# Dense stages in two token groups, with the first block's expert rows gathered beside the second group

### What is the reference?

```python
# x: 512 tokens x 2048, float32; one layer
a = rmsnorm(h, norm_mix_g)
z = a @ w_in                                   # 2048 x 7424: conv GLU | q | k | v | gates
y_conv = conformer_conv(zc, ...)               # GLU, causal depthwise conv of 31 taps, LayerNorm, silu, @ w_conv_out
y_attn = banded_sink_attention(q, k, v) @ w_attn_out   # chunks of 64 tokens see themselves and the chunk before
h = h + (g_conv * y_conv + g_attn * y_attn) @ w_out
xn = rmsnorm(h, norm_ffn_g)
q = (xn @ w_q).reshape(B, T, 8, 2, 128)        # 8 heads, two half keys each
s = einsum("bthpd,hpnd->bthpn", q, sub_keys)   # 128 sub keys per half
s1, i1 = top_k(s[..., 0, :], 16); s2, i2 = top_k(s[..., 1, :], 16)
top_s, pos = top_k(s1[:, None] + s2[None, :], 16)      # 16 of 256 per head
idx = i1 * 128 + i2 (at pos); gates = softmax(top_s)
# per token 8*16 = 128 experts of 16384; tables of 2048-element float32 rows
hid = einsum("tkd,td->tk", u_tab[idx], xn)
h = h + einsum("tk,tkd->td", gelu(hid) * gates, v_tab[idx])
return rmsnorm(h, final_norm_g)
```

### What does the change do?

Tokens are split into two groups: block 0 (128 tokens), and blocks 1 to 3 (384 tokens). Each group runs all dense stages with all 106 weight units, so the units are loaded twice, into four buffers of fp32 without a split; a product is one plain fp32 matmul. All products of the dense stages use PSUM banks 0 to 3; banks 4 to 7 hold the normed input of the experts and later their sum. Block 0's working buffers lie in the ring, which has seven slots in place of eight. While the second group's dense stages run, the rows of block 0 are gathered; VectorE handles all of that block's `peer_u` and `peer_v` rows. The order of VectorE's program is laid out in Python with a clock that assumes a duration for each operation: rows and conv taps are put in until the next dense operation is due. From block 1 on TensorE takes every fourth `peer_v` row as before. GpSimd takes its offsets directly from `idx`, and waits for one head's 16 indices at a time. All programs are unrolled.

```diff
-T = 512
-TB = T // P
+TB = 4
-RING = 8
-ROUNDS = HK // RING
+NW = 4
+RING = 7
+GROUPS = ((0,), (1, 2, 3))
...
+        raw = sb("raw", [P, NW, UK, UC])
+        xy = PS[:, 4:8, :].rearrange("p b t -> p (b t)")
+        y_pe = PS[:, 0:4, :].rearrange("p b t -> p (b t)")
...
+        def on_pe(m, n):
+            return m > 0 and n % VP == VP - 1
...
-            def unit(n, slot, bank, start, stop, k0, acts=None, parts_before=None):
-                pe.wait_ge(lo_done, n)
-                        for j, (w, a) in enumerate(((Wh, hi[k]), (Wl, hi[k]), (Wh, lo[k]))):
-                            ins = pe.matmul(PS[:, bank + b, :], w[:, slot, k, b * P:(b + 1) * P], a,
...
+            def unit(g, i, bank, tag, acts, start, stop, at_visit=None):
+                n = g.unit0 + i
+                s = n % NW
+                pe.wait_ge(w_loaded[s], 16 * (n // NW + 1))
+                for b in range(2):
+                    if start:
+                        claim(bank + b, (*tag, b))
+                    for k in range(UK):
+                        ins = pe.matmul(PS[:, bank + b, 0:g.t], raw[:, s, k, b * P:(b + 1) * P], acts[k],
+                                        start=start and k == 0, stop=stop and k == UK - 1)
...
+            input_T(g1)
+            dense(g1)
+            dense(g2)
...
+            def u_row(m, n):
+                s, before = row_slot(m, 0, n)
+                v.wait_ge(gathered[s], 16 * (before + 1))
+                v.scalar_tensor_tensor(out=ring[:, s, :], in0=ring[:, s, :], scalar=1.0, in1=xy, op0=ALU.mult, op1=ALU.mult,
+                                       accum_out=hid[:, n:n + 1]).then_inc(slot_used[s], 1)
...
+            def until(t):
+                nonlocal turns
+                while clock < t:
+                    turns += 1
+                    if (turns % 5 and step_taps()) or step_rows() or step_taps():
+                        continue
+                    break
...
+            input_T(g1)
+            dense(g1)
+            rows = all_rows()
+            dense(g2)
+            here = ("end",)
+            while ended < 0:
+                step_rows()
...
+            for m in range(TB):
+                for part, table in enumerate((peer_u, peer_v)):
+                    for n in range(HK):
+                        if part == 0 and n % TOPK == 0:
+                            pool.wait_ge(idx_ready, PH * m + n // TOPK + 1)
+                        s, before = row_slot(m, part, n)
+                        if before:
+                            pool.wait_ge(slot_used[s], before)
+                        elif s == 4:
+                            pool.wait_ge(ranked, 1)
+                        pool.indirect_dma_start(ring[:, s, :], None, table[0],
+                                                bass.IndirectOffsetOnAxis(idx[:, m, n:n + 1], 0)).then_inc(gathered[s], 16)
...
+            for n in range(2 * UNITS):
+                i = n - UNITS
+                unit(n)
```

More of the change, by code:

```diff
@@ L20 @@
 from contextlib import ExitStack
+from dataclasses import dataclass, field
 import numpy as np
@@ L47 @@
 K0 = Q0 + QDIM
-V0 = K0 + NKV * HD
-G0 = V0 + NKV * HD
+G0 = K0 + 2 * NKV * HD
 CHUNK = 64
@@ L108, with __post_init__, stat @@
-_count_banks()
+GROUPS = ((0,), (1, 2, 3))
+U_KV, U_Q, U_GLU, U_A, U_B, U_OUT, U_PQ, UNITS = 0, 2, 10, 26, 50, 74, 90, 106
+MIX_ORDER = [("gate", 0)] + [s for it in range(1, 8) for s in (("gate", it), ("branch", it - 1))] + [("branch", 7)]
+QK_V, PT_V, PV_V, PER_V = 0, 2, 4, 5
+@dataclass
+class Group:
+    n: int
+    blocks: tuple
+    xs: object = None
+    aT: object = None
+    h: object = None
+    qT: object = None
+    OT: object = None
+    uT: object = None
+    kvT: object = None
+    glusig: object = None
+    Sc: object = None
+    PT: object = None
+    acc: object = None
+    sig: object = None
+    mu: object = None
+    rstd: object = None
+    sq: object = None
+    mixT: object = None
+    xnT: object = None
+    skraw: object = None
+    skT: object = None
+    qchunk: object = None
+    sc: object = None
+    bestv: object = None
+    besti: object = None
+    topv: object = None
+    topi: object = None
+    xjunk: object = None
+    hjunk: object = None
+    xbank: int = 0
+    nb: int = field(init=False)
+    t: int = field(init=False)
+    t0: int = field(init=False)
+    unit0: int = field(init=False)
+    heads0: int = field(init=False)
+    visits: int = field(init=False)
+    unit_us: float = field(init=False)
+    def __post_init__(self):
+        self.nb = len(self.blocks)
+        self.t = self.nb * P
+        self.t0 = self.blocks[0] * P
+        self.unit0 = UNITS * self.n
+        self.heads0 = 4 * self.blocks[0]
+        self.visits = 2 if self.nb == 1 else 4
+        self.unit_us = 32 * (self.t / 1200 + 0.004)
+    def stat(self, at, n=None):
+        return 40 * self.n + at, 40 * self.n + at + (self.nb if n is None else n)
@@ new lines, in unit_source @@
+def unit_source(i):
+    if i < U_Q:
+        return "w_in", (i - U_KV) % 2 * UK, K0
+    if i < U_GLU:
+        j = i - U_Q
+        return "w_in", j % 2 * UK, Q0 + j // 2 * UC
+    if i < U_A:
+        j = i - U_GLU
+        return "w_in", j % 2 * UK, j // 4 * UC + (CONV if j % 4 < 2 else 0)
+    if i < U_OUT:
+        branch, j = divmod(i - U_A, U_B - U_A)
+        for what, it in MIX_ORDER:
+            if what == "gate":
+                if j < 2:
+                    return "w_in", j * UK, G0 + (D if branch == 0 else 0) + it * UC
+                j -= 2
+            else:
+                if j < 1:
+                    return ("w_attn_out", "w_conv_out")[branch], 0, it * UC
+                j -= 1
+    if i < U_PQ:
+        j = i - U_OUT
+        return "w_out", j % 2 * UK, j // 2 * UC
+    j = i - U_PQ
+    return "peer_w_q", j % 2 * UK, j // 2 * UC
@@ L111, in build, with visit, visits_of @@
+def visit(g, w):
+    i, r = divmod(w, PER_V)
+    n = 4 * g.nb
+    if r == QK_V and i < n:
+        return "qk", i
+    if r == PT_V and 1 <= i <= n:
+        return "pt", i - 1
+    if r == PV_V and 1 <= i <= n:
+        return "pv", i - 1
+    return None
+def visits_of(g):
+    return max(16 * g.visits, PER_V * (4 * g.nb) + PV_V + 1)
 def build(nc, x, norm_mix_g, w_in, conv_dw_w, conv_dw_b, conv_ln_g, conv_ln_b, w_conv_out, attn_sinks,
@@ L136, in build @@
[L136 to L140, removed]
+        kT = sb("kT", [P, NKV, TB * P])
+        vtok = sb("vtok", [P, TB, P])
+        H0 = sb("H0", [P, D])
+        top0 = sb("top0", [P, 2, 2 * PH * TOPK])
+        idx = sb("idx", [P, TB, HK], U32)
+        pick = sb("pick", [P, 2, TOPK, TOPK])
+        cand = sb("cand", [P, TOPK, TOPK])
+        cand2 = sb("cand2", [P, TOPK * TOPK])
@@ new lines, in build @@
+        tops = sb("tops", [P, PH, TOPK])
+        sumv = sb("sumv", [P, TOPK])
+        sumi = sb("sumi", [P, TOPK], U32)
+        sump = sb("sump", [P, 2, TOPK], U32)
+        sumf = sb("sumf", [P, 2, TOPK])
+        isel = sb("isel", [P, 2, TOPK])
+        rs = sb("rs", [P, 2, PH])
+        gates = sb("gates", [P, HK])
+        hid = sb("hid", [P, HK])
+        hact = sb("hact", [P, HK])
+        raw = sb("raw", [P, NW, UK, UC])
+        A = sb("A", [P, 3 * D])
+        B = sb("B", [P, 3 * D])
@@ new lines, in build, with cut @@
+        O = sb("O", [P, 8 * 3 * P])
+        U = sb("U", [P, CC * (3 * P + PAD)])
+        M = sb("M", [P, 10 * 3 * P])
+        ring = sb("ring", [P, RING, D])
+        PS = ctx.enter_context(nc.psum_tensor("PS", [P, 8, 512], F32))
+        def cut(t, at, *dims):
+            n = int(np.prod(dims))
+            flat = t[:, at:at + n]
+            if len(dims) == 1:
+                return flat
+            names = "abcd"[:len(dims)]
+            spec = " ".join(names)
+            return flat.rearrange(f"p ({spec}) -> p {spec}", **{c: d for c, d in zip(names[1:], dims[1:])})
@@ new lines, in build @@
+        slot = [ring[:, s, :] for s in range(RING)]
+        t1, t3 = P, 3 * P
+        g1 = Group(0, GROUPS[0], xbank=0,
+                   xs=cut(slot[0], 0, 1, D), aT=cut(slot[4], 0, KD, t1), h=cut(H0, 0, 1, D),
+                   qT=cut(slot[0], 0, 8, t1), OT=cut(slot[2], 1024, 8, t1), Sc=cut(slot[1], 0, 2, HG, 2 * P),
+                   PT=cut(slot[2], 0, HG, 2, P), uT=cut(slot[3], 0, CC, t1 + PAD), kvT=cut(slot[3], 1280, 2, t1),
+                   glusig=cut(slot[3], 1536, 2, t1), acc=cut(slot[3], 1792, 2, t1), sig=cut(slot[6], 0, 4, t1),
+                   mu=cut(slot[6], 512, t1), rstd=cut(slot[6], 640, t1), sq=cut(slot[6], 768, 2, t1),
+                   mixT=cut(slot[0], 0, KD, t1), xnT=cut(slot[4], 0, KD, t1), skraw=cut(M, 0, 16, P),
+                   skT=cut(slot[5], 0, 16, NK), qchunk=cut(slot[6], 0, 4, t1), sc=cut(slot[6], 1024, 1, NK),
+                   bestv=cut(slot[6], 1152, 1, TOPK), besti=cut(slot[6], 1168, 1, TOPK).bitcast(U32),
+                   topv=cut(top0[:, 0, :], 0, 1, 2 * PH, TOPK), topi=cut(top0[:, 1, :], 0, 1, 2 * PH, TOPK),
```

(284 more changed lines are left out.)

1642 lines of the change are left out of this document (680 added, 962 removed).

### Where does the old version spend its time?

How to read it: one execution, slowest core, us unless ns; L and a number is a source line. 1 busy time by engine, 2 the same in 40 slices (tenths; PEclk the granted TensorE clock), 3 DMA queues, 4 the chain that set the end, 5 groups by cost and what they waited for, 6 DMA issues and landing times.

```text
span 3926.7 us, 27049 instructions
## 1 busy us (share of the span) xinstructions
PE 2004.9 (51%) x7649; PEld 1350.6 (34%) x7649; DVE 2965.2 (76%) x3277; ACT 465.4 (12%) x639; POOL 997.2 (25%) x1172
## 2 busy tenths in 40 slices
PE   7999999999999400055510025540005651002555
PEld 6777887889988300022200012210002220000221
DVE  3344887433248899988889988889998888998776
ACT  3334322312131000000000000000000000000000
POOL 0000000000000143333333334334333333333332
PEclk9999999999999755577755567775557776555777
DMA  4222232234322499999999999999999999999998
GB/s 137 83 68 68 87 98 93 94 97 153 102 80 86 160 422 422 422 411 422 422 412 422 422 417 422 422 414 422 422 422 414 422 422 413 422 422 422 422 422 335
DMA packets 260748, 1201.42 MB, mean 306 GB/s; under 512 B 18480, under 2 KB 127328, under 8 KB 127840
## 3 DMA queue, kind: packets, MB, share of 16 engines
q0 software_dynamic: 147456, 1073.81, 65.9%
q1 hardware_dynamic: 112720, 122.86, 9.8%
q10 hardware_dynamic: 528, 4.19, 0.3%
HBM read 1196.59 MB, written 4.19 MB: 306 GB/s over the span
## 4 chain that ended last, share of the span: by engine, by line
PE 40%; DMA 39%; DVE 10%; issue 9%; ACT 1%; DVEq 1%; POOLq 0%; SPq 0%; POOL 0%; ACTq 0%
PE PS L652 25%; DMA ring<-in_peer_u,idxs 20%; DMA ring<-in_peer_v,idxs 18%; PE PS L855 8%; PE PS L801 4%; DVE ring L1264 4%; DVE PS L1255 3%; PE PS L636 0%; PE PS L718 0%; ACT G L448 0%; PE PS L824 0%; DVEq L1261 0%; DMA raw<-in_w_in 0%; DVE XH L1288 0%; DVE XH L1286 0%
## 5 line engine op out<-in xcount | busy, mean ns | idle before, releaser
L855 PE MATMUL PS<-ring,G 128*128 128x512 f32 x1024 | 738.4, 888 | 1854.8 <-DMA ring<-in_peer_v,idxs 1854.8
L1264 DVE SCALAR_TENSOR_TENSOR ring<-ring,PS 128x2048 f32<-128x2048 f32 x512 | 1161.0, 2287 | 72.0 <-DMA ring<-in_peer_u,idxs 71.2
L855 PEld LDWEIGHTS PS<-ring,G 128*128 128x128 f32 x1024 | 282.8, 290 | 2309.7 <-issue 2309.7
L1255 DVE SCALAR_TENSOR_TENSOR PS<-ring,hact,PS 128x2048 f32<-128x2048 f32 x384 | 904.5, 2355 | 185.9 <-DMA ring<-in_peer_v,idxs 109.5
L373 POOL DMA_INDIRECT ring<-in_peer_v,idxs x512 | 481.1, 940 | 795.7 <-PE PS L855 334.5
L373 POOL DMA_INDIRECT ring<-in_peer_u,idxs x512 | 482.5, 942 | 778.4 <-DVE ring L1264 728.4
L900 DVE TENSOR_TENSOR Wl<-raw,Wh 128x2048 fp32r<-128x2048 f32 x106 | 242.9, 2291 | 331.9 <-ACT Wh L403 328.3
L652 PE MATMUL PS<-aTh,Wh 128*128 128x512 f32 x1184 | 464.3, 392 | 2.3 <-ACT B L455 0.9
L652 PE MATMUL PS<-aTl,Wh 128*128 128x512 f32 x1184 | 460.9, 389 | 0.0
L652 PE MATMUL PS<-aTh,Wl 128*128 128x512 f32 x1184 | 460.8, 389 | 0.0
L365 POOL COPY idxs<-B 128x8 uint32 x128 | 25.1, 196 | 995.8 <-DVEq L877 995.0
(11 more groups left out here) (179 smaller groups left out, 1584.6 us busy)
## 6 DMA issues: line engine op xcount, KB each, us to landing
raw<-in_w_in SPq DMA_DIRECT2D x58, 1024.0 KB, 5.3
raw<-in_w_out SPq DMA_DIRECT2D x16, 1024.0 KB, 5.3
raw<-in_peer_w_q SPq DMA_DIRECT2D x16, 1024.0 KB, 5.2
raw<-in_w_attn_out SPq DMA_DIRECT2D x8, 1024.0 KB, 5.2
raw<-in_w_conv_out SPq DMA_DIRECT2D x8, 1024.0 KB, 5.3
ring<-in_peer_u,idxs POOLq DMA_INDIRECT x512, 16.7
ring<-in_peer_v,idxs POOLq DMA_INDIRECT x512, 13.6
XH<-in_x SPq DMA_DIRECT2D x4, 1024.0 KB, 7.8
```

The source lines that it names most:

```text
L855: ins = pe.matmul(PS[:, 4 + b, :], diag[:, j % DG, :], ring[:, s, b * T:(b + 1) * T], start=j == 0, stop=j == HK // VP - 1)
L1255: v.scalar_tensor_tensor(out=y_ps, in0=ring[:, s, :], scalar=hact[:, bass.ds(r * tiles + n, 1)], in1=y_ps, op0=ALU.mult, op1=ALU.add).then ...
L1264: v.scalar_tensor_tensor(out=ring[:, s, :], in0=ring[:, s, :], scalar=1.0, in1=xn_ps, op0=ALU.mult, op1=ALU.mult, accum_out=hid[:, bass.ds ...
```

### How fast was the old version?

| quantity | value |
|---|---|
| time of the profiled execution | 3928.46 us |
| span in the trace | 3926.7 us |
| TensorE busy | 2004.9 us, 51% |
| VectorE busy | 2965.2 us, 76% |
| ScalarE busy | 465.4 us, 12% |
| GpSimd busy | 997.2 us, 25% |
| gather queue (q0, software) | 147456 packets, 1073.81 MB, 65.9% of 16 engines' span |
| weights and the rest (q1, hardware) | 112720 packets, 122.86 MB, 9.8% |
| weight unit, issue to landing | 5.3 us |

### What happened to the run time?

Faster: a run takes 6.6% less time than it did.

The kernel after the change takes 3673.11 us (median of 4 runs, 3669.20 to 3675.29) against 3929.81 us before: a ratio of 0.9345, 95% interval 0.9329 to 0.9361. It is 6.5% faster.

What follows compares the result with a forecast made beforehand. The prediction took TensorE's dense stages, then the DMA-bound gather, as the kernel's limits. It summed 540 (block 0 dense) + 1310 (blocks 1 to 3 dense) + 1915 (remaining gathers) = 3765 us, range 3650 to 3900.

Steps and rivals of the forecast that it cites:

- 636 us of DMA-bound gather: Fetching block 0's expert rows, to be hidden under the dense stages of blocks 1 to 3: about 636 us.
- the dense stages of blocks 1 to 3: Second group's stage, beside block 0's rows: 1310 us, with TensorE at 1240 including attention and transposes.
- the dense stages of block 0: First group's stage: 413 us for 106 weight units, 540 us with the start, attention and norms.
- A record (one of the two passes of a product) with 128 columns: TensorE in block 0's dense stages: 0.122 us a record, 32 records or 3.9 us a weight unit.
- start, attention and norms: Block 0's first stage outside its weight units: 127 us, within the 540 us that also hold 413 us of units.
- A record of 384 columns: TensorE in the second group's dense stages: 0.33 us a record, 10.7 us a unit, 1136 us in all.
- VectorE nearly equals TensorE, and each will wait for the other: Second group's stage: VectorE 1170 us, nearly TensorE's share; both run in fixed order and wait at times.
- the prediction's own counter-case: Strongest way to a slower kernel: second stage about 1530 us, end at 3985 us; chance of slower 0.11.
- Weights queue behind gathered rows: Second group's stage: engines wait in turn, only half of 636 us hidden, stage about 1530 us; chance of slower 0.11.
- DMA is not the limit on average: Second group's stage: DMA has 636 + 385 us of work, below the stage's 1310 us.
- The other three blocks: Final gather of blocks 1 to 3, bound by DMA: 3 x 636 = 1908 us, 1915 with seams.

### Why the kernel became faster, and which steps of the prediction held

**Main cause: block 0's gather now runs under dense work.** The prediction was that 636 us of DMA-bound gather would be hidden under the dense stages of blocks 1 to 3. This held. The DMA-bound stretch at the end fell from 2573.7 to 1909.9 us, 664 us less: one block of 643 us, and 20 us from the other three. With VectorE made to finish all of block 0's rows before it begins the dense work of blocks 1 to 3, and all else kept, the kernel took 4109.63 us (one run) in place of 3673.11 us. So that overlap is worth 437 us, and without it the change is 4.6% slower than the kernel before.

**The price: dense work twice, 306 us.** The remaining gather starts 407 us later than before, at 1760 in place of 1353 us. With a quarter of the bytes in block 0's rows it starts at 1659 us; the other 306 us are the second pass over the weights, together with the new kind of product. Per unit the chain before had 21.78/2 = 10.9 us for 512 columns with three fp32r products. After it has 7.15/2 = 3.6 us for 128 columns and 20.64/2 = 10.3 us for 384, 13.9 us together. That is 3.0 us more for each of the 90 units outside `w_out`, 270 us. The 16 units of `w_out` have other shapes. Before, 15 of them took 173.06 us, hence 185 us for 16. After, the first group's products are busy for 57.2 us, and the second group's took 166.0 us where nothing disturbed them, 39 us more together. In sum 309 us, close to the 306 us seen.

**The first group was priced too high.** I gave the dense stages of block 0 540 us; they took 457. A record (one of the two passes of a product) with 128 columns was put at 0.122 us, from the busy time of the score products. These come in series of 16, and the busy time of a series includes the end of its last record, 1.95 us in all. In the chain of the kernel before (start, length, what) the same 16 take 1.78 us, 0.111 each:

```profile
1232.04 1.78 PE PS L824 x16
```

In the kernel after, a long series took 7.15/64 = 0.112 us a record. And 127 us for start, attention and norms was too much: the units take 90 x 3.58 + 57 = 379 us, so 78 us are left. These two, 83 us together, are nearly all of the 92 us between the 3765 us forecast and the 3673 us measured.

**The dense stages of blocks 1 to 3 came out near their price by luck.** I gave them 1310 us, 1240 for TensorE and 70 for waits; they took 1303 us. With a quarter of the bytes in block 0's rows they took 1202 us, so 1240 us was 38 us too much, and what was lost above that was 101 us and not 70. The two errors nearly cancel. A record of 384 columns took 20.64/64 = 0.3225 us against the 0.33 us assumed, and the forecast had a slip of its own: 32 records at 0.33 us are 10.6 us and not 10.7, so 1119 us for 106 units and not 1136.

**The step that failed: "VectorE nearly equals TensorE, and each will wait for the other".** I put VectorE at 1170 us in this stage, 680 for rows with gaps and choices and 490 for dense work. It was busy for 989 of the 1303 us, 600 on rows and 389 on all the rest. With three quarters of its work on block 0's rows taken away, 405 us less, the kernel took 3666.22 us, 7 us less. With its work left whole and a quarter of the bytes in block 0's rows, the stage was 101 us shorter and TensorE waited only 11 us for VectorE. The lost time came from elsewhere.

**It came from the prediction's own counter-case.** "Weights queue behind gathered rows" was named as the way to a slower kernel and priced at 220 us above the 1310 us. (It was said to hide only half of the 636 us; half would have been 318 us.) It happened, at 101 us in all: with a quarter of the bytes in block 0's rows, at equal VectorE time, the kernel took 3570.23 us, 103 us less. Of the 101 us in the stage, 73 us are time in which TensorE did nothing, about 10 of them behind a late load of `x` on the weights' queue. The other 28 us are the same products taking longer, with the granted clock at 0.96 over the stage in place of 0.99: after a wait of 7.9 us the granted clock stood at 1.2 GHz for the first 4 us of the next unit, which took 12.5 us in place of 10.3 us.

"DMA is not the limit on average" was true, with a share of 0.78 in that stage, but an average says nothing of stretches with both queues full. There the two queues got through equal numbers of packets, 2324 against 2323 in 46 us, and a weight packet is 1.0 KB against 7.3 KB. The weights keep 51 GB/s there, while TensorE uses 1.05 MB in 10.3 us, 102 GB/s. Four buffers hold about 41 us of work and then drain at half speed: the rows began to flow again at 462 us, and TensorE was first out of weights at 521 us. The loss stayed at 100 us, as far as the trace shows, because taps of the convolution and attention come between the rows through most of the stage. From 800 to 1000 us 38 rows were issued, against 17 in the 46 us above, and TensorE was busy for all of the 200 us. No run changed that order.

**The other three blocks** were forecast at 1915 us and took 1910 us.

In sum: 664 us removed, 306 us paid for the second pass, 101 us for loads behind gathered rows, 257 us gained. What was not tried is a second pass without plain fp32 products, so how the 306 us divide between the narrower pass and the other kind of product stays open.

### What carries over to other kernels?

When a stage bound by DMA follows one bound by TensorE, splitting off a small first group of tokens so that its transfers start early can pay even if all weights are streamed and multiplied twice: compare what leaves the end (here 664 us) with the extra time of the second pass (306 us, from the time per unit in long series of products) and with what the transfers cost the dense stage (101 us). Where two queues with packets of different size share the DMA engines, work out the share of the one with small packets in a stretch where both are full, not from the average. More buffers, or smaller pieces of gather between the weights, were not tried here. Before blaming a busy engine for pace, take away its work and, separately, the bytes of its transfers: here 405 us less of one gave 7 us, and the other gave 103 us.

### What did the runs show of the hardware that was not expected?

- Two queues with work shared the DMA engines by packets and not by bytes: 2324 gather packets (16.93 MB) beside 2323 weight packets (2.33 MB) in 46 us. A 1 MB load that lands in 5.3 us alone then took 36 to 46 us of the chain.
- A plain fp32 product of 128 columns kept a pace of 0.112 us a record, 0.22 us a product, over 64 records in a row, with DMA moving 274 GB/s on average through the first 457 us, nearly all of it on the weights' queue (120.73 of 125.42 MB).
- Waiting for a weight unit costs TensorE twice: after 7.9 us without work the granted clock was 0.50 for the next 4 us, and over the stage these slower products came to 28 us beside 73 us of waiting.
- Unrolled programs brought no fetch cost that shows: instruction queues moved 1.08 and 0.39 MB in place of 0.41 and 0.16 MB, at 0.1% of the DMA span.
